# The first norm's gain moved from the activations into the projection weights

### What does this kernel compute?

```
def rmsnorm(x, g):
    xf = x.astype(jnp.float32)
    y = xf * lax.rsqrt(jnp.mean(xf * xf, axis=-1, keepdims=True) + RMS_EPS)
    return (y * g.astype(jnp.float32)).astype(x.dtype)

xn = rmsnorm(h, attn_norm_g[l])
proj = xn @ w_in[l]          # q, k, v of 16 heads of width 128, and 8 forget gates
...                          # attention by heads, output projection, cross attention,
                             # a gated MLP with a short convolution, a final norm
```

### What does the change do?

The 16 instructions per tile of x that multiplied by gain and inverse root become one that multiplies by the inverse root alone. The casts of the head weights become multiplications by the gain, in two halves of 1024 columns, placed at separate steps (30 and 31, 34 and 35, 37 and 38). The load of the V weights is issued at step 36 in place of 35. The gate weights are multiplied by the gain too.

```
-                if p + 2 < NH and k in (28 if p == MEM_A - 1 else 12, 32, 35):
-                    sp_stage(('w', p + 2, {32: 0, 35: 2}[k] if k >= 32 else 1))
+                if p + 2 < NH and k in (27 if p == MEM_A - 1 else 12, 32, 36):
+                    sp_stage(('w', p + 2, {32: 0, 36: 2}[k] if k >= 32 else 1))
...
+    def pool_gain(u, half):
+
+        kind, a, b = u
+        pool.wait_ge(s_stg, 16 * (STGNO[u] + 1))
+        if a:
+            pool.wait_ge(s_unit, UDONE(a - 1, 'KQV'[b], (7, 3, 7)[b]))
+        c = 8 * half
+        ins = pool.tensor_tensor(out=(wk, wq, wvv)[b][:, c:c + 8, :], in0=stage[:, 1024 * half:1024 * half + 1024].rearrange("p (a b) -> p a b", a=8),
+                                 in1=gains[:, G_ATTN, c:c + 8].unsqueeze(2).to_broadcast([128, 8, 128]), op=ALU.mult)
+        if half:
+            ins.then_inc(s_wc, 1)
...
-            pool.tensor_copy(out=(wk, wq, wvv)[b][:].rearrange("p a b -> p (a b)"), in_=stage[:]).then_inc(s_wc, 1)
+            pool_gain(u, 0)
+            pool_gain(u, 1)
...
-        pool.tensor_copy(out=wzb[:], in_=wzf[:]).then_inc(s_eps, 1)
+        pool.tensor_tensor(out=wzb[:], in0=wzf[:], in1=gains[:, G_ATTN, :].unsqueeze(2).to_broadcast([128, KC, 8]), op=ALU.mult).then_inc(s_eps, 1)
...
+        WCAST = {30: (1, 0), 31: (1, 1), 34: (0, 0), 35: (0, 1), 37: (2, 0), 38: (2, 1)}
...
-                if p + 2 < NH and k in (31, 34, 37):
-                    pool_cast(('w', p + 2, {31: 1, 34: 0, 37: 2}[k]))
+                if p + 2 < NH and k in WCAST:
+                    pool_gain(('w', p + 2, WCAST[k][0]), WCAST[k][1])
...
-        for kc in range(KC):
-            ins = dve.scalar_tensor_tensor(out=xnT[:, kc, c0:c0 + w], in0=xt[n % 4][:, kc, 0:w], scalar=gain(G_ATTN, kc), in1=rs[n % 2][:, 0:w], op0=ALU.mult, op1=ALU.mult)
-        ins.then_inc(s_xn, 1)
+        dve.tensor_tensor(out=xnT[:, :, c0:c0 + w], in0=xt[n % 4][:, :, 0:w], in1=rs[n % 2][:, 0:w].unsqueeze(1).to_broadcast([128, KC, w]), op=ALU.mult).then_inc(s_xn, 1)
```

More of the change, by code:

```diff
@@ L514, in sp_after @@
         sp.wait_ge(s_yout, 512)
+    def pool_gain(u, half):
[8 more added lines that the diff above has]
+            ins.then_inc(s_wc, 1)
     def pool_cast(u):
         kind, a, b = u
-        pool.wait_ge(s_stg, 16 * (STGNO[u] + 1))
         if kind == 'w':
-            if a:
-                pool.wait_ge(s_unit, UDONE(a - 1, 'KQV'[b], (7, 3, 7)[b]))
-            pool.tensor_copy(out=(wk, wq, wvv)[b][:].rearrange("p a b -> p (a b)"), in_=stage[:]).then_inc(s_wc, 1)
+            pool_gain(u, 0)
+            pool_gain(u, 1)
         else:
+            pool.wait_ge(s_stg, 16 * (STGNO[u] + 1))
             if a < 2:
```

### What does the profiler show before the change?

How to read it: one execution, slowest core, us unless ns; L and a number is a source line. 1 busy time by engine, 2 the same in 40 slices (tenths; PEclk the granted TensorE clock), 3 DMA queues, 4 the chain that set the end, 5 groups by cost and what they waited for, 6 DMA issues and landing times.

```text
span 2776.9 us, 65618 instructions; the slowest of 8 cores (2767.3 to 2776.9 us)
## 1 busy us (share of the span) xinstructions
PE 2641.2 (95%) x24340; PEld 1973.1 (71%) x24340; DVE 1436.4 (52%) x2784; ACT 1203.2 (43%) x2135; POOL 576.0 (21%) x357
## 2 busy tenths in 40 slices
PE   4779999999999999999999999899999999999996
PEld 3557777777777777777777666578888888854442
DVE  5975665445344444356656721467677766720004
ACT  4543444455555555554434534544444444421211
POOL 2121221001001100012211157631111111124223
PEclk9889999999999999999999999999999999999998
DMA  8853322122112211133222475256444444354453
GB/s 245 245 149 108 106 84 84 50 80 95 50 51 81 81 49 35 30 106 108 91 92 77 129 272 180 73 161 211 152 153 149 143 150 152 135 190 174 181 197 140
DMA packets 82121, 349.81 MB, mean 126 GB/s; under 512 B 9744, under 2 KB 26384, under 8 KB 55184
## 3 DMA queue, kind: packets, MB, share of 16 engines
q1 hardware_dynamic: 81808, 345.60, 37.4%
HBM read 324.76 MB, written 20.81 MB: 124 GB/s over the span
## 4 chain that ended last, share of the span: by engine, by line
PE 88%; DVE 5%; DMA 2%; issue 2%; ACT 1%; POOL 1%; SPq 1%; DVEq 0%; ACTq 0%; POOLq 0%
PE ps L975 23%; PE ps L648 19%; PE ps L657 16%; PE ps L991 10%; PE ps L756 5%; PE ps L778 5%; PE ps L902 4%; DMA sb_xt<-xr 2%; PE ps L758 2%; DVE sb_xnT L1388 2%; PE ps L1000 1%; PE ps L785 1%; PE ps L882 1%; DVE sb_h L1545 1%; PE ps L864 1%
## 5 line engine op out<-in xcount | busy, mean ns | idle before, releaser
L1368 DVE TENSOR_TENSOR sb_dacc<-sb_P,sb_dacc 128x516 f32<-128x516 bf16 x576 | 435.9, 757 | 338.2 <-ACT sb_P L1067 235.2
L657 PE MATMUL ps<-sb_wv,sb_xnT 128*128 128x128 bf16 x8192 | 505.7, 219 | 0.1
L648 PE MATMUL ps<-sb_xnT,sb_wk 128*128 128x512 bf16 x2048 | 499.0, 385 | 5.9 <-DVE sb_xnT L1388 5.9
L657 PEld LDWEIGHTS ps<-sb_wv,sb_xnT 128*128 128x128 bf16 x8192 | 480.9, 98 | 13.7 <-issue 1.7
L648 PEld LDWEIGHTS ps<-sb_xnT,sb_wk 128*128 128x128 bf16 x2048 | 200.7, 99 | 203.5 <-issue 22.4
L1219 ACT ACTIVATE sb_y<-sb_t,sb_convb,sb_convw 128x512 f32<-128x512 f32 x176 | 143.2, 814 | 360.4 <-DVE sb_t L1514 360.3
L756 PE MATMUL ps<-sb_q,sb_kT 128*128 128x258 bf16 (+1 forms) x1280 | 272.9, 270 | 10.9 <-ACT sb_P L1061 6.3
L991 PE MATMUL ps<-sb_aT,sb_wd 128*128 128x512 bf16 x1232 | 266.1, 379 | 0.0
L1061 ACT ACTIVATE sb_P<-ps 128x516 bf16<-128x516 f32 x288 | 172.2, 599 | 202.3 <-PE ps L758 178.3
L778 PE MATMUL ps<-sb_P,sb_V 128*128 128x258 bf16 (+1 forms) x1280 | 242.9, 271 | 6.3 <-DVE sb_P L1339 5.8
L535 POOL TENSOR_TENSOR sb_cs<-sb_kbf,sb_cs 128x512 f32<-128x512 bf16 (+1 forms) x96 | 119.2, 1241 | 584.6 <-ACT sb_kbf L1030 581.3
(11 more groups left out here) (169 smaller groups left out, 3566.8 us busy)
## 6 DMA issues: line engine op xcount, KB each, us to landing
sb_ws<-wup SPq DMA_DIRECT2D x88, 1024.0 KB, 5.8
sb_stage<-wh SPq DMA_DIRECT2D x48, 1024.0 KB, 5.1
sb_ws<-wdn SPq DMA_DIRECT2D x64, 704.0 KB, 6.3
sb_cs<-csk SPq DMA_DIRECT2D x64, 512.0 KB, 3.4
sb_xt<-xr SPq DMA_DIRECT2D x28, 1024.0 KB, 7.9
sb_ws<-wo SPq DMA_DIRECT2D x16, 1024.0 KB, 6.9
sb_cs<-csq SPq DMA_DIRECT2D x32, 258.0 KB, 2.9
sb_hT<-xh SPq DMA_DIRECT2D x4, 2064.0 KB, 33.6
```

The lines of the kernel that those rows point to most:

```text
L648: ins = pe.matmul(ps[:, BANK[i], 0:n], lhsT=w[:, kc, :], rhs=xnT[:, kc, c0:c0 + n], start=(kc == 0), stop=(kc == KC - 1))
L657: ins = pe.matmul(ps[:, BANK[i], 128 * t:128 * t + 128], lhsT=xnT[:, kc, c0:c0 + 128], rhs=wvv[:, kc, :], start=(kc == 0), stop=(kc == KC ...
L1368: dve.tensor_tensor(out=dacc[:], in0=P[:], in1=dacc[:], op=ALU.add).then_inc(s_da, 1)
```

### What were the times without the change?

| what | value |
| --- | --- |
| device time, median of 3 | 2780.44 us |
| the profiled execution: its time, its span | 2777.94 us, 2776.9 us |
| TensorE busy in the span | 2641.2 us (95%) |
| VectorE, ScalarE, GpSimd busy | 1436.4, 1203.2, 576.0 us |
| TensorE busy, 260 to 1000 us | 736.02 of 740 us, granted clock 1.00 |
| TensorE busy, 1000 to 1650 us | 632.20 of 650 us, granted clock 1.00 |
| VectorE's scaling of x (L1388), 512 instructions, 32 tiles | 139.5 us busy, first at 22.5, last at 192.4 us |
| GpSimd's casts of head weights, up to 420 us | 1.9 to 2.6 us mean each |

### What happened to the run time?

The kernel needs nearly the same time, 0.38% more.

The change made the kernel slower. Over ten executions each the median is 2790.14 us after and 2780.09 us before; the ratio is 1.0038, 95% interval [1.0027, 1.0049], so some 10 us are lost. Executions in which cores of one die were disturbed are left out of every ratio and of every time given under the experiments.

A forecast was written before the change was run, and what follows sets the result against it. The prediction took the first stage as bound by transfers of x up to 100 us, then by VectorE towards its end. It summed 2780.4 - 18 + 4 + 2 = about 2768 us, range 2756 to 2780.

The forecast's parts named there:

- The stage's gain: First stage: freeing some 50 us of VectorE starts the last K at about 175 us, 18 us earlier.
- the bound of 2.8: First stage: scaling one tile of x, 2048 columns on VectorE, takes at most 2.8 us instead of 4.4.
- The start of the last K: End of first stage: K of the last tile's group starts at about 175 us instead of 193.11.
- The doubling of GpSimd's work: Head weights: GpSimd's product takes about 4.7 us per weight where the cast took 1.89.
- The start of the heads: Start of the heads: K's and V's longer weight products are exposed, 2.8 us twice, counted as 4 us lost.
- The heads: 42 later weights: products add about 2.8 us each, mostly with slack; contention with VectorE costs TensorE perhaps 2 us.
- The named way to the other side: Stage gains only 4 us, GpSimd's products cost all heads 15: about 2795 us; slower by over 0.2% had chance 0.09.

### Why was the prediction wrong?

**The main cause.** The gain was moved onto an engine that shuts another one out. A weight takes GpSimd 3.8 us as a product where the cast took 1.9, and while it runs, VectorE's operations with two inputs in SBUF are held: at the end of head 0 one of 0.43 us took 2.06 and one of 0.17 took 1.77, and TensorE waited for both. With plain casts in the same halves at the same steps the kernel took 2753.0 us (ratio 0.9907 [0.9891, 0.9923]) where the changed kernel has the ratio 1.0038: 36 us for the product alone. V's weights, which fall on the passage from one head to the next, account for 27 of them: with V's weights alone cast plainly the ratio was 0.9941. In the changed kernel's heads TensorE waited 12.9 us more for VectorE than before and 4.9 us for late V weights, and was busy for 8.3 us more at a lower clock. That the hold lengthens the heads by itself is shown by one more product on GpSimd that nobody needs, at four heads' ends of the kernel with plain casts: the kernel took 2760.2 us, and heads 1 to 4 took 370.3 us in place of 365.7. With V's casts lengthened to 4.2 us by memsets instead, which read nothing, it took 2756.1 us.

**The stage's gain, forecast at 18 us: right, somewhat small.** The first scores started 22.9 us earlier. VectorE was the limit at the end (40.28 of 42 us busy), the transfers took over, and a tile took 2.29 us, under the bound of 2.8. The start of the last K, put at 175 us, came at 173.15, 20 us earlier than before; the remaining 2 to 3 us are not of that sum: this K ran in 3.61 us in place of 5.90, at a higher clock. With the scaling of x changed alone the kernel took 2757.4 us, 20 us less than before.

**The doubling of GpSimd's work, forecast at 4.7 us for a weight: right in kind, too long in size.** Scaled from 1.17 us for 512 columns; measured 3.75 to 3.9 us. The error went the harmless way and is not what failed.

**The start of the heads, forecast at a loss of 4 us: it lost 4.8 us up to the first scores of head 1.** TensorE waited 2.29 us for K's weights and 1.78 us for V's, as forecast. The holds of the first masks, 1.43 and 1.93 us for operations that take about 0.2, were not in the sum. Not all of it is the product's: with plain casts in halves the same stretch lost 2.8 us too. Up to the last output scaling of head 0 the loss is 7.2 us, and what was added is the first passage between two heads, as below.

**The heads, forecast at a loss of 2 us: they lost 25.5 us. This is the step that failed.** The prediction said that the products come "mostly with slack of several steps" and that contention, "whose small operations delay the probabilities, costs TensorE perhaps 2 us in all". The slack was mostly there: in the heads TensorE waited for V's weights three times, 4.9 us in all, and never for K's. But slack of the weights does not cover a hold of VectorE, for which TensorE waited 12.9 us more than before, and the price of 2 us for it came from no row. An operation loses up to the rest of the running GpSimd instruction, and the loss falls on one place: V's weights come where one head passes into the next, where the halving of the sums (0.43 us alone, 2.06 held) and the causal mask (0.17 alone, 1.77 held) follow one another and TensorE waits for both. The two halves made two holds in a row. The trace before had shown it: the cast of V's weights at 310.43 us had stretched a sum of 0.70 us to 1.71 and was over 1.7 us ahead of the halving at 313.98. It had begun 3.6 us ahead of it. With plain casts at the new steps, and the load a step later, V's weights begin 1.8 us ahead at that place, with K's weights multiplied and V's cast 0.7, after the change 0.1. So the later load and the longer product of K's weights moved V's product to where it costs most. A pause was also followed by a lower clock: a granted clock of 0.83 over 10 us, and eight matmuls in 3.38 us in place of 1.89. Heads 6 to 9 lost nothing (342.5 us against 342.4): at the start of head 7 V's product began 2.0 us behind the start of the halving, which kept its 0.43 us.

**The named way to the other side** had this mechanism ("the longer products on GpSimd slow VectorE and the weights in all heads by about 1 us each") at 15 us, with a stage that gains only 4. The mechanism came true at 25.5 us, while the stage gained 22.9. Its chance of 0.09 was low for a cost that the trace before already showed at single operations.

The Trainium skill, page "SBUF — State Buffer", section "Who interferes with whom", states that the ports that VectorE and GpSimd share are an exclusive lock, and that a VectorE instruction with two SBUF inputs contends with a GpSimd instruction that reads SBUF, not with one that only writes it. This case's traces agree on both: the halving took 2.06 us in place of 0.43 beside a product, and a sum kept its usual 0.70 us beside a memset. The Trainium skill, page "GPSIMD Engine Reference", section "Elementwise — side-by-side cycle accounting", gives 4497 ns on GpSimd and 2293 ns on VectorE for a TENSOR_TENSOR add of 2048 f32 columns. VectorE's product took 2293 ns in the median here; GpSimd's, of another form (one input broadcast, bf16 out), took less than the page's figure, 2 x 1.90 us.

**What stays open.** No run has the waits without the lower clock, so that the waits brought about its 8.3 us is read from one place of the trace and not shown by itself. Whether V's weights would cost nothing in every head if they came a little earlier or later was not tried; heads 6 to 9 only suggest it. How the 9 us of K's and Q's weights divide between the two was not measured either.

### What carries over to other kernels?

Work moved to GpSimd is priced twice: by its own slack, and by what VectorE does in that time. Look in the timeline for VectorE operations with two SBUF inputs that overlap a GpSimd instruction and are longer than their median; if TensorE waits on one of them, or would once the GpSimd instruction is twice as long or comes a little later, the cost returns in each round in which they meet. A gain in a stage that runs once (22.9 us here) is easily lost to a small cost in a loop that runs 15 times (1.7 us each in the mean, from nothing to 4.9 by head).

### What did the runs show of the hardware?

- A GpSimd instruction holds VectorE by what it reads: a cast of 1024 columns stretched a VectorE operation of 0.43 us to 1.28, a product of 1024 columns to 2.06; beside memsets of 0.95 us sums took 0.68 and 0.70 us, as they do alone. VectorE's MAX8 with one SBUF input kept its 0.16 us beside products too (0.18 at the most). The hold goes the other way as well: before, GpSimd's product of 258 columns took 4.59 us beside VectorE's products of x, 0.68 alone.
- GpSimd's TENSOR_SCALAR with a scalar per partition, f32 to bf16, is dear in small pieces and in large ones: 128 columns took 0.60 us, 344 took 1.14 and 1032 took 2.9 (the two last in the unchanged part behind the heads). So 1024 columns took 4.8 us in eight pieces, against 1.90 us as one TENSOR_TENSOR. A cast took 1.04 us for 1024 columns and 1.89 for 2048.
- One VectorE TENSOR_TENSOR over 16 x 128 columns with a broadcast input took 2.29 us, where 16 SCALAR_TENSOR_TENSOR of 128 columns had taken 4.4 us.
